# Latent attention on one core: the narrow units of each head pair put between the wide units of the pair before, and four smaller reorderings

**Profile.** How to read it: one execution, slowest core, us unless ns; L and a number is a source line. 1 busy time by engine, 2 the same in 40 slices (tenths; PEclk the granted TensorE clock), 3 DMA queues, 4 the chain that set the end, 5 groups by cost and what they waited for, 6 DMA issues and landing times.

```text
span 2474.1 us, 29733 instructions
## 1 busy us (share of the span) xinstructions
PE 2422.1 (98%) x11494; PEld 1921.9 (78%) x11494; DVE 1690.2 (68%) x2052; ACT 1058.4 (43%) x1501; POOL 139.0 (6%) x227
## 2 busy tenths in 40 slices
PE   8999989999999999999999999999999999999997
PEld 6887755588888888888788777788778888888885
DVE  5238777645877778698873665455588877786888
ACT  5225676634433333333642333343456433334336
POOL 1002100000000010000001000000001000100001
PEclk9999989999999999999999999999999999999999
DMA  6110000133433371600134122233445433615103
GB/s 220 50 43 23 1 1 1 52 127 111 153 103 113 126 280 60 238 1 18 43 102 155 44 69 76 70 133 134 148 138 187 170 103 103 247 50 198 50 1 136
DMA packets 76245, 252.21 MB, mean 102 GB/s; under 512 B 6320, under 2 KB 6368, under 8 KB 76080
## 3 DMA queue, kind: packets, MB, share of 16 engines
q1 hardware_dynamic: 43792, 131.08, 16.4%
q0 software_dynamic: 32320, 119.32, 12.9%
HBM read 186.78 MB, written 62.91 MB: 101 GB/s over the span
## 4 chain that ended last, share of the span: by engine, by line
PE 76%; DVE 10%; issue 3%; ACT 3%; DVEq 0%; ACTq 0%
PE ps L2630 24%; PE ps L2996 20%; PE ps L3034 18%; PE ps L3164 6%; DVE opQ_lo L2070 1%; PE ps L2927 1%; DVE opQ_lo L2067 1%; DVE spot L2112 1%; DVE ql_raw L2107 1%; PE ps L2957 1%; PE ps L3091 1%; PE ps L3110 1%; PE ps L2878 1%; PE ps L2937 1%; PE ps L3100 1%
## 5 line engine op out<-in xcount | busy, mean ns | idle before, releaser
L3034 PE MATMUL ps<-opQ_hi 128*128 128x512 f32 x896 | 350.3, 391 | 2.8 <-DVE opQ_lo L2070 2.8
L3034 PE MATMUL ps<-opQ_hi,opQ_lo 128*128 128x512 f32 x896 | 348.7, 389 | 0.0
L3034 PE MATMUL ps<-opQ_lo,opQ_hi 128*128 128x512 f32 x896 | 348.7, 389 | 0.0
L2630 PE MATMUL ps<-opP_hi,w_hi 128*128 128x512 f32 x640 | 199.2, 392 | 2.3 <-ACT Z L1125 1.1
L3034 PEld LDWEIGHTS ps<-opQ_hi 128*128 128x128 f32 x896 | 168.2, 188 | 42.2 <-DVE opQ_lo L2070 7.1
L2630 PE MATMUL ps<-opP_lo,w_hi 128*128 128x512 f32 x640 | 197.1, 389 | 0.0
L2630 PE MATMUL ps<-opP_hi,w_lo 128*128 128x512 f32 x640 | 197.0, 389 | 0.0
L3034 PEld LDWEIGHTS ps<-opQ_hi,opQ_lo 128*128 128x128 f32 x896 | 168.2, 188 | 35.2
L3034 PEld LDWEIGHTS ps<-opQ_lo,opQ_hi 128*128 128x128 f32 x896 | 168.2, 188 | 34.6 <-issue 0.2
L1246 ACT ACTIVATE opQ_hi<-spot 128x1024 fp32r<-128x1024 f32 x80 | 84.9, 1061 | 235.9 <-PE ps L3034 196.5
L845 ACT ACTIVATE w_hi<-w_stage 128x1024 fp32r<-128x1024 f32 x104 | 109.3, 1051 | 168.8 <-PE ps L2630 145.7
(11 more groups left out here) (432 smaller groups left out, 4755.2 us busy)
## 6 DMA issues: line engine op xcount, KB each, us to landing
w_stage<-in_w_stream SPq DMA_DIRECT2D x104, 512.0 KB, 3.7
h_spill<-T POOLq DMA_DIRECT2D x56, 512.0 KB, 5.0
pair_raw<-in_w_stream SPq DMA_DIRECT2D x26, 1024.0 KB, 5.9
spot<-in_w_stream SPq DMA_DIRECT2D x24, 1024.0 KB, 7.0
spot<-h_spill POOLq DMA_DIRECT2D x24, 1024.0 KB, 9.2
qh_raw<-in_w_stream SPq DMA_DIRECT2D x8, 1024.0 KB, 11.6
ql_raw<-h_spill POOLq DMA_DIRECT2D x8, 1024.0 KB, 7.4
g_spill<-T POOLq DMA_DIRECT2D x16, 512.0 KB, 2.9
```

What stands on the lines that cost most here:

```text
L2630: mm = pe.matmul(ps[:, psum + half, :], weight, operand[:, k, half * HALF:(half + 1) * HALF], start=(begin and x == 0 and weight is wh and ...
L3034: mm = pe.matmul(ps[:, down_bank(sc, f) + m, :], weight, operand, start=(g == 0 and kt == 0 and weight is wh and operand is hi), stop=(g = ...
```

**Starting point.**

| | us |
|---|---|
| median of three runs | 2482.2 |
| the three runs | 2482.2, 2475.32, 2482.71 |
| the profiled execution | 2475.77 |
| its span | 2474.1 |

**Computes.**

```
o_g = rms_norm(o_g, gla_out_norm[i]).reshape(B, S, GLA_WIDTH) * jax.nn.silu(g_r)
...
for blk in range(S // Q_BLOCK):
    qs, qe = blk * Q_BLOCK, (blk + 1) * Q_BLOCK
    qb, kb, vb = q[:, qs:qe], k[:, :qe], v[:, :qe]
    logits = jnp.einsum('bqhd,bkhd->bhqk', qb, kb).astype(jnp.float32) * scale
    logits = jnp.where(k_chunk <= q_chunk, logits, -jnp.inf)
    probs = jax.nn.softmax(logits, axis=-1).astype(vb.dtype)
    outs.append(jnp.einsum('bhqk,bkhd->bqhd', probs, vb))
...
h = h + jnp.concatenate([o_g, o_m], axis=-1) @ w_out[i]
```

**Modification.**

1. The units' order: quarter 0 (narrow) of pairs 1 to 3 is laid alternately with quarter 3 (wide) of the pair before, four and four. The narrow groups' transposes go to a third home, PT2. Homes, outputs and values follow from the order by tables (`GROUPS`, `OUTPUTS`, `LAST_UNIT`).
2. The linear attention's roots of heads 2 and 3 are square roots taken straight from PSUM in place of a copy and a logarithm; the inverse is 16 reciprocals of 128 columns on VectorE. Its finish and its casts move to other units.
3. Scores of units 0 and 1 are computed, and their maxima taken, within the last window's `tokens`; the first two exponentials go ahead of the last query copy; the table warmed there is the exponential's.
4. The first block of the output projection starts at unit 61, one product per iteration, and VectorE's low parts for it move ahead of two maxima and normalisations.
5. The last merged tile is made and split in two halves of 512 columns, with the next block's weights cast before and subtracted between.
6. At the up projection the two logarithms are taken one after the other, then the two exponentials, with a weight cast before the second logarithm.

```diff
+MIXED_AT = (13, 17, 57, 59)
+INVERT_AT = (13, 15, 17, 19, 24, 25, 26, 27, 29, 31, 33, 35, 40, 41, 42, 43)
+FINISH_AT = (8, 9, 10, 11, 45, 47, 49, 51)
-QBLOCKS = [(pr, qt, par) for pr in range(MH // 2) for qt in range(WIN) for par in range(2)]
+QBLOCKS = [unit for quarter in range(3) for unit in quarter_units(0, quarter)]
+for _pr in range(1, MH // 2):
+    for _narrow, _wide in zip(quarter_units(_pr, 0), quarter_units(_pr - 1, 3)):
+        QBLOCKS += [_narrow, _wide]
+    QBLOCKS += quarter_units(_pr, 1) + quarter_units(_pr, 2)
+QBLOCKS += quarter_units(MH // 2 - 1, 3)
...
-        PT = [at("PT0", [P, 2, WIN, 2 * P], PB + 32), at("PT1", [P, 2, WIN, 2 * P], PB + 48)]
+        PT = [at("PT0", [P, 2, WIN, 2 * P], PB + 32), at("PT1", [P, 2, WIN, 2 * P], PB + 48), at("PT2", [P, 2, 2, 2 * P], RB)]
...
-                    act.activation(head_root[h], banks(2 * h, 2), ACT.Copy).then_inc(g["ln"], 1)
+                    act.activation(head_root[h], banks(2 * h, 2), ACT.Sqrt, scale=1.0 / GDV, bias=eps_c).then_inc(g["ln"], 1)
...
-            act.activation(small[:, 46:47], one_c, ACT.Ln)
+            act.activation(small[:, 46:47], one_c, ACT.Exp)
             keys_out(7)
-            root_log(2)
-            queries_out(7)
-            root_log(3)
             weights_of(0)
             weights_of(1)
+            queries_out(7)
...
-                if u in (6, 8, 10, 12):
+                if u in (6, 8):
                     root_inverse((u - 6) // 2)
-                if u in (24, 26, 28, 30):
-                    k = (u - 24) // 2
+                if u in MIXED_AT:
+                    k = MIXED_AT.index(u)
...
-            merged_high(DT - 1)
+            next_high(B_WO2, B_WO2 // 2, 0)
+            for half in range(2):
+                act.wait_ge(s["mrg"], DT + half)
+                act.activation(opQ_hi[:, DT - 1, cols_of(half)], X[:, DT - 1, cols_of(half)], ACT.Copy).then_inc(operand_hi, 1)
...
-                    half_root(n4, 1, 5, mix_r[1])
-                    half_root(n5, 0, 6, end_r[0])
+                    half_log(n4, 1, 5, mix_r[1])
                 if n:
                     res_high(1, n - 1)
                 w_high(B_UPA + n + 2, (B_UPA + n + 2) // 2, n % 2)
+                if n == 0:
+                    half_log(n5, 0, 6, end_r[0])
+                    half_root(n5, 0, 6, end_r[0], log=False)
+                    half_root(n4, 1, 5, mix_r[1], log=False)
...
+            def gla_invert(i):
+
+                h, c = 2 + i // 8, slice(i % 8 * P, (i % 8 + 1) * P)
+                v.wait_ge(g["ln"], GH)
+                v.reciprocal(head_root[h][:, c], head_root[h][:, c]).then_inc(g["inv"], 1)
...
+                if w == WIN - 1:
+                    maximum(0)
+                    maximum(1)
...
+                if u == 61:
+                    mixed_low(1)
+                elif u == 62:
+                    mixed_low(2)
                 if u + 2 < len(QBLOCKS):
                     maximum(u + 2)
                 if u + 1 < len(QBLOCKS):
                     normalise(u + 1)
-                if 8 <= u < 16:
-                    gla_out(u - 8)
+                if u in FINISH_AT:
+                    gla_out(FINISH_AT.index(u))
+                if u in INVERT_AT:
+                    gla_invert(INVERT_AT.index(u))
+                if u == 60:
+                    mixed_low(0)
+                elif u == 63:
+                    mixed_low(3)
...
+            last_merged(0)
+            next_low(B_WO2, None, 0)
+            last_merged_low(0)
+            last_merged(1)
+            last_merged_low(1)
...
+                if w == WIN - 2:
+                    pe.wait_ge(mha["tok"], 4 * w + 5)
+                    scores_of(0)
+                    scores_of(1)
                 turn(Qtok, 4 * w + 4, mha["ke"], w + 1, w)
...
+                for i, group in enumerate(GROUPS[:14]):
+                    if LAST_UNIT[group] + 3 == u:
+                        values(i)
                 if u == 60:
                     values(14)
                 turn_weights(u)
+                if u == 61:
+                    pe.wait_ge(w_lo_done, B_WOUT + 1)
+                    pe.wait_ge(evac_done, B_WOUT)
+                    pe.wait_ge(mha["exp"], 63)
+                if u >= 61:
+                    first_output((u - 57,), begin=(u == 61))
             values(15)
+            first_output((7,))
             pe.wait_ge(mha["o"], 8)
+            first_output((0, 1, 2, 3), end=True).then_inc(mm_done, 1)
```

More of the change, by code:

```diff
@@ L363, in upper_groups, with home_no, turned_home, home_free @@
             return sum(1 for pr, qt, par in QBLOCKS[:u] if qt >= 4)
-        def turned_home(i):
-            return PT[i % 2 if i < 15 else 0]
+        def home_no(group):
+            if group not in WIDE_GROUPS:
+                return 2
+            return 0 if group == GROUPS[-1] else (1 + WIDE_GROUPS.index(group)) % 2
+        def turned_home(group):
+            return PT[home_no(group)]
+        def home_free(group):
+            earlier = [i for i in range(GROUP_NO[group]) if home_no(GROUPS[i]) == home_no(group)]
+            return earlier[-1] + 1 if earlier else 0
+        def output_ready_at(pr, b):
+            return max(GROUP_NO[pr, 2 * b], GROUP_NO[pr, 2 * b + 1]) + 1
         def pairs_before(x, p):
@@ L467, in normed, with cols_of @@
                 stream(eng, b0, n, step, n0, 1)
+        def cols_of(half):
+            return slice(half * HALF, (half + 1) * HALF)
         def end_pair(tiles, h, j):
@@ L2495, in _ @@
                 v.wait_ge(s["sig"], n * 2 + 2)
+                if n == DT - 1:
+                    break
                 for q in range(2):
@@ L2901, in turn, with scores_of @@
                 mm.then_inc(mha["turned"], 1)
+            def scores_of(u):
+                pr, qt, par = QBLOCKS[u]
+                h, width = 2 * pr + par, (qt + 1) * P
+                if pr == 0:
+                    pe.wait_ge(mha["ke"], qt + 1)
+                    pe.wait_ge(mha["qe"], qt + 1)
+                if u >= 2:
+                    pe.wait_ge(mha["exp"], u - 1)
+                for c in range(0, width, HALF):
+                    n = min(width - c, HALF)
+                    mm = pe.matmul(ps[:, 2 * (u % 2) + c // HALF, 0:n], QT[0:QKD, h, qt * P:(qt + 1) * P], KT[0:QKD, h, c:c + n],
+                                   start=True, stop=True)
+                mm.then_inc(mha["scores"], 1)
             keys_values(0)
@@ L2957, in values, with output_ready, first_output @@
                         mm = pe.matmul(ps[64 * par:64 * par + 64, 6 + quarter // 2, (quarter % 2) * 256 + c:(quarter % 2 + 1) * 256],
-                                       VA[:, kt, h * 64:(h + 1) * 64], turned_home(i)[:, par, kt, c:256], start=(kt == 0), stop=(kt == last))
+                                       VA[:, kt, h * 64:(h + 1) * 64], turned_home((pr, quarter))[:, par, kt, c:256], start=(kt == 0), stop=(kt == last))
                 mm.then_inc(mha["pv"], 1)
-            scores_of(0)
-            scores_of(1)
+            def output_ready(k):
+                return O_WOUT + (k + 4) % 8 + 1
+            def first_output(ks, begin=False, end=False):
+                return product(0, 0, wcols, opP_hi, opP_lo, ks, output_ready, True, begin=begin, end=end)
             for u in range(len(QBLOCKS)):
```

118 lines of the change are left out of this document (63 added, 55 removed).

**Estimate beforehand.** TensorE was taken as the bound, time being won only where it waits or runs at half clock. 8.85-3.4-2.35-1.5-0.3 = +1.3 us gave 2477.1 profiled, 2483.5 on the median's level; forecast 2480, range 2474 to 2486, with rivals 2466 to 2489.

**Effect.** The kernel needs nearly the same time, 0.28% more.

| | before | after |
|---|---|---|
| median of 20 runs, us | 2477.54 (2474.96 to 2482.71) | 2484.61 (2480.67 to 2487.89) |
| ratio | | 1.0028, 95% interval 1.0021 to 1.0034 |
| profiled execution, us | 2475.77 | 2485.22 |

The change makes the kernel 7.1 us slower. I had forecast 1.3 us more, which I called no change.

What follows compares the result with a forecast made beforehand.

Steps and rivals of the forecast that it cites:

- step 1: New order in the pair regions: wide scores wait on one bank pair's 4.8 us ring; a clean region takes 34.3 us.
- the clock falls in a zone: Rival, chance 0.06, slower: three zones at half clock for 13 us, 3 us each, make 2486, or 2492 on the median's level.
- Step 2: Linear attention's finish: reciprocals of 1.0 us on VectorE, partly covered; regions and quarter 2 together +8.85 us, new order included.
- pair regions 0 / 1 / 2, clock full: Latent attention's three pair regions, new order and moved finish work together: 0, +3.0 and +4.25 us.
- quarter 2 of pairs 1, 2, behind the region: Reciprocals among quarter 2's value matmuls, mostly covered by them and a wide unit: +0.8 us for each pair.
- head: Start of attention: third scores at 339.4, half clock kept at its old length, -3.4 us; about 3 more if it never fell.
- tail: First output block started in TensorE's waits; a 1.5 us wait opens behind the fourth product; -2.35 us.
- merge: Second block's merge in halves: -1.5 us, with the second bank 0.35 late and the third block's weights 0.25 late.
- up projection: Fewer table loads there, but VectorE must scale, evacuate and make low weights after the last root: -0.3 us.
- step 6: Up projection: two of four table loads go; -0.3 us.
- interleaving doesn't pay: Judges the rival that interleaving pays, chance 0.27, faster: regions work-bound, 2468 if neutral, 2462 with 2 us less each.
- VectorE as the bound: Rival, chance 0.05, slower: reciprocals uncovered, 16 of 1.0 us instead of 3 us of cost, 2490.

Runs made afterwards that it cites:

- `e13`: The changed kernel in its new order, with VectorE's reciprocals and finish passes moved out of the zones, behind value matmuls: 2473.7 us.
- `e7`: The changed kernel with the 16 reciprocals of 128 columns left out: 2479.4 us.
- `e5`: The changed kernel once more, unaltered, for a second profiled execution: 2483.0 us in one run.
- `e4`: The changed kernel with each zone's units laid narrow, narrow, wide, wide, twice: 2475.8 us.
- `e1`: The changed kernel with the units in the old order, pair after pair, all other edits kept: 2469.9 us.
- `e2`: The kernel before with the new order of units and the third home alone: 2484.9 us.
- `e11`: The kernel before with units laid narrow, narrow, wide, wide and the third home, nothing else: 2482.3 us.
- `e12`: The changed kernel in the old order, with VectorE's reciprocals and finish passes behind value matmuls, some passes earlier than in a first such version: 2466.3 us.
- `e14`: The kernel before with the new order and third home alone, plus small filler matmuls that nobody reads in its zones: 2486.8 us.

**Why the prediction was wrong, step by step.**

**The mechanism of step 1 was right.** Offsets of wide scores from the region's start, forecast 2.75, 7.1, 12.6 and 17.4; in pair 1 of `e13` (weight loads, region from 396.6):

```profile
399.26 0.30 PEld L2999 LDWEIGHTS ps<-KT,QT 96*128 96x128 f32 x2
...
403.54 0.30 PEld L2999 LDWEIGHTS ps<-KT,QT 96*128 96x128 f32 x2 [0.60 <-ACT Pb L1148]
...
408.97 0.36 PEld L2999 LDWEIGHTS ps<-KT,QT 96*128 96x128 f32 x2
...
413.83 0.30 PEld L2999 LDWEIGHTS ps<-KT,QT 96*128 96x128 f32 x2 [0.58 <-ACT Pb L1148]
```

That is 2.7, 6.9, 12.4 and 17.2, and the clean region 34.2 to 34.3 for a forecast of 34.3. Pair 2 alone with the order: forecast 3.2 us above the old, measured 34.18 - 31.10 = 3.1.

**The step that failed** is the rival "the clock falls in a zone", which I gave 0.06 and left out of the sum ("two thirds busy is far more than there"). It came true in all three zones of both profiles. In form it was off too: four falls of 3 to 7 us where I wrote three of 13, at 1.5 to 4.6 us a zone where I wrote 3. Its sum, 6.6 to 8.0 if the prices add, is more than the 5.8 that the forecast lacks (7.1 measured, 1.3 forecast). The sign of being wrong that I had set down, half clock new in a zone, was there. The forecast's reason against it was the busy share. Compare two stretches: in the order alone from 402.87 to 409.73 TensorE was busy 5.57 of 6.86 us and the clock held; in the changed kernel from 402.96 to 410.30 it was busy 5.65 of 7.34, and the clock fell at the end. The reciprocals that fill VectorE there (7.12 of 7.34 us, against 4.43 of 6.86) stretch the wait: the two wide scores are 4.65 us apart for 4.17. The busy share alone doesn't tell the two apart, though: in `e7`, pair 2, it was 7.03 of the 8.32 us up to 447.50, and the clock fell then, while the order alone did the same work and kept it. In pair 1 the longer wait and the fall came together each time; what decides a fall stays open.

**The reciprocals' path was wrong too.** Step 2 lets the four of quarter 2 be covered by the value matmuls at 0.8 us a pair, and the zone's own cost 0.6. By the rows above three of the four of quarter 2 run in the next region, one of them just ahead of the wide maximum. At full clock a region with its reciprocals costs 1.15 us more (pair 1), and how that divides between the two groups no run shows.

**Terms of the sum.**

| term | forecast | measured |
|---|---|---|
| pair regions 0 / 1 / 2, clock full | 0 / +3.0 / +4.25 | +1.1 / +3.4 / +4.3 |
| falls of the clock in them | 0 | +6.6 to +8.0 |
| quarter 2 of pairs 1, 2, behind the region | +1.6 | 0 (4.0 us each, as before) |
| head | -3.4 | -3.4 (`e5`, by unit 12's scores) |
| tail | -2.35 | -2.2 |
| merge | -1.5 | -2.05 |
| up projection | -0.3 | -0.5 |

Head: in `e5` the scores of unit 12 come at 357.55 for 361.26, of which 0.3 were there before attention began; the third scores come at 339.3, within the forecast's 339 to 340. In the first profile unit 12's came at 358.31, with all work some 3.0 us late by then (0.8 at the start, 2.2 from the fall at 229): 6 us gained, with no half clock at the head, near my "about 3 more". As a sign against the forecast a head without half clock was no use, since it trades places with the other fall.

Quarter 2: a reciprocal took 0.946 us for my 1.0, and TensorE's stretch of quarter 2 didn't grow; what its four cost is part of the next region's number.

```profile
L1933 DVE RECIPROCAL head_root<-head_root 128x128 f32<-128x128 f32 x16 | 15.1, 946 | 0.0
```

Between this and the 8-column one of 0.195 us a column costs 6.3 ns. The Trainium skill (VectorE: DVE Perf Modes, First, the fixed hardware budget) has a repeat count of 8 for it; eight cycles a column at that page's 0.96 GHz would be an estimated 1.07 us for the columns alone, more than the 0.946 of the whole instruction, so the trace doesn't bear eight cycles out, and the row decides.

Tail: the wait that I had named stands where I put it, 1.39 us for my 1.5, behind the fourth product:

```profile
500.70 0.66 PE L3026 MATMUL ps<-ident,Pb 128*128 128x128 f32 x4 [0.21 <-DVE Pb L2000]
...
505.38 3.46 PE L3046 MATMUL ps<-PT,VA 128*64 128x256 f32 x32
...
508.77 0.74 PE L2713 MATMUL ps<-opP_hi,w_hi 128*128 128x512 f32 x2
...
511.84 0.70 PE L2713 MATMUL ps<-opP_hi,w_hi 128*128 128x512 f32 x2 [1.39 <-DVE opP_lo L2036]
```

In the earlier trace rows the last transposes and values waited 1.60, 0.90 and 0.83 us; now 0.21 is left of that. Merge: against the waits in the earlier trace rows only one is left, 0.30 us, so the two small delays I had put in weren't there. Up projection: the wait of 2.09 us in the earlier trace rows is 1.59 now.

```profile
1750.64 0.19 PEld L3269 LDWEIGHTS ps<-opQ_hi,w_hi 128*128 128x128 f32 x1 [0.30 <-DVE w_lo L1618]
...
1835.45 1.28 ACT L1501 ACT_TABLE_LOAD   x1
...
1839.33 1.28 ACT L1508 ACT_TABLE_LOAD   x1
1845.07 0.19 PEld L3269 LDWEIGHTS ps<-opQ_hi,w_hi 128*128 128x128 f32 x1 [1.59 <-DVE w_lo L1618]
```

Two loads remain, one before the logarithms (L1501) and one before the exponentials (L1508), as step 6 counted them. By the Trainium skill (ScalarE: Activation LUTs, Table sets: the hidden batching unit) the second wouldn't be needed; the rows show it, 1.28 us.

The other rivals: interleaving doesn't pay. In each of five comparisons (after and `e4` with `e1`, `e2` and `e11` with before, which differ in the order alone, and `e13` with `e12`, which differ in unit numbers too) pair after pair is faster. VectorE as the bound came true in part, at 1.15 us a zone. The level of the runs was also off: I set the forecast between two levels, 2475.8 and 2482.2; twenty runs of before have their median at 2477.5, so the sum alone would have said 2478.8. The measured 2484.6 is 5.8 above that. The spread of before goes with the clock too: beside `e1` to `e14`, its runs with a mean granted clock of 0.996 took 2474.4 to 2477.9, those with 0.993 took 2479.6 to 2482.1. The table's differences give 5.9 to 7.3: 6.6 to 8.0 for the clock, 1.5 for the regions at full clock, 0.15 for the tail, less 1.6 for quarter 2 and 0.75 for merge and up projection.

**What to carry to other kernels.**

Count what a pipeline's ring takes per pair of banks, not only per engine: putting short work between long pieces halves the banks that the long pieces use, and the wait moves from the short stretch into the long one. Work that is spare on an engine belongs where TensorE runs something that doesn't wait for that engine (value matmuls here); moving the same 16 reciprocals and 8 passes (with some casts) gave 10.9 us in the new order (2484.6 to 2473.7) and 3.6 in the old (2469.9 to 2466.3). An instruction placed by unit number runs where its own engine's loop has got to, which can be a stretch later than that unit on TensorE: look up its time, not its number. And where a change lengthens TensorE's waits, put a fall of the clock into the sum with a chance of its own: here falls took 1.5 to 4.6 us a region, where VectorE's reciprocals themselves took 1.15.

**What the runs showed of the hardware.**

Half clock can be short: about 3.4 us, then full again, with TensorE in matmuls throughout; the one at the head had lasted 13.2 us. In pairs 1 and 2 one such stretch cost 1.9 and 1.5 us. They came at the same unit in both profiles of the changed kernel, at the same price. A fall isn't tied to the new order: in `e1` the clock fell from 452.5 to 455.9, where finish passes of VectorE lay among narrow units, and it didn't in `e12`, which has them elsewhere. Nor does equal work mean an equal clock: 8.3 us with the same matmuls at the same offsets kept the clock in `e2` and lost it in `e7`, pair 2. And two stretches far apart are coupled: in all profiles with the new head, half clock at 229 goes with a full clock at the head, and full clock at 229 with half clock at the head, beginning between 336.6 and 340.3. What decides between the two wasn't tried.
